# Query panels multiplied as plain float32 from their load buffers, and the latent's norm weights moved into two evacuations

**Profiler page.** The page is one execution under the profiler, slowest core; times in us unless marked ns, Lnnn a source line. Parts: engine busy times, 40 slices in busy tenths (PEclk is TensorE's granted clock), DMA queues, the critical chain, the costliest instruction groups (busy, mean ns, idle before and its releaser), DMA issues. The chain is left out here.

```text
span 424.5 us, 5200 instructions; the slowest of 8 cores (418.1 to 424.5 us)
## 1 busy us (share of the span) xinstructions
PE 363.6 (86%) x1870; PEld 305.5 (72%) x1870; DVE 304.6 (72%) x446; ACT 249.9 (59%) x369; POOL 35.7 (8%) x46
## 2 busy tenths in 40 slices
PE   0474999999999998878688899987958999999993
PEld 0363888899999995556476698875736888887882
DVE  1398869586988999754564433439588999998984
ACT  2666546446634536658585941446265988887771
POOL 0268000000200000000002510000000000000000
PEclk9966999999999999998696999999898999999998
DMA  8987899904599998886300006459654999999941
GB/s 203 333 293 249 251 268 350 321 24 148 176 318 321 326 315 262 254 276 208 98 2 0 0 2 200 198 168 361 234 212 125 281 323 341 336 337 314 339 196 51
DMA packets 26572, 95.64 MB, mean 225 GB/s; under 512 B 2801, under 2 KB 2801, under 8 KB 26546
## 3 DMA queue, kind: packets, MB, share of 16 engines
q1 hardware_dynamic: 26546, 95.31, 69.2%
HBM read 94.77 MB, written 0.52 MB: 224 GB/s over the span
## 5 line engine op out<-in xcount | busy, mean ns | idle before, releaser
L165 ACT ACTIVATE whi<-raw 128x1024 fp32r<-128x1024 f32 (+2 forms) x65 | 66.7, 1038 | 55.0 <-DMA raw<-in_panels 32.1
L172 DVE TENSOR_TENSOR wlo<-raw,whi 128x1024 fp32r<-128x1024 f32 (+2 forms) x65 | 77.3, 1200 | 22.0 <-ACT whi L165 21.6
L172 DVE TENSOR_TENSOR wlo<-xraw,whi 128x1024 fp32r<-128x1024 f32 x54 | 64.8, 1222 | 7.9 <-ACT whi L165 7.2
L187 PE MATMUL ps<-whi,uhi 128*128 128x296 f32 (+3 forms) x176 | 60.8, 345 | 7.2 <-DVE wlo L172 7.2
L165 ACT ACTIVATE whi<-xraw 128x1024 fp32r<-128x1024 f32 x54 | 56.3, 1058 | 15.2 <-PE ps L189 15.0
L188 PE MATMUL ps<-wlo,uhi 128*128 128x296 f32 (+3 forms) x176 | 59.5, 338 | 0.0
L189 PE MATMUL ps<-whi,ulo 128*128 128x296 f32 (+3 forms) x176 | 59.3, 337 | 0.0
L187 PEld LDWEIGHTS ps<-whi,uhi 128*128 128x128 f32 x176 | 33.3, 189 | 14.1 <-DVE wlo L172 10.9
L187 PE MATMUL ps<-uhi,whi 128*128 128x512 f32 (+1 forms) x96 | 35.1, 366 | 7.0 <-DVE ulo L498 7.0
L249 DVE SCALAR_TENSOR_TENSOR ada_raw<-ada_raw,csil 128x1024 f32<-128x1024 f32 x32 | 38.7, 1250 | 2.0 <-DMA ada_raw<-in_w_ada 2.0
L187 PE MATMUL ps<-whi,u2hi 128*128 128x512 f32 x88 | 36.3, 413 | 1.2 <-DVE u2lo L1270 0.7
(11 more groups left out here) (258 smaller groups left out, 684.1 us busy)
## 6 DMA issues: line engine op xcount, KB each, us to landing
raw<-in_panels SPq DMA_DIRECT2D x58, 512.0 KB, 7.4
xraw<-in_panels SPq DMA_DIRECT2D x54, 512.0 KB, 9.7
ada_raw<-in_w_ada SPq DMA_DIRECT2D x16, 1024.0 KB, 8.6
gsig<-in_w_ada SPq DMA_DIRECT2D x8, 1024.0 KB, 9.3
arena<-in_x SPq DMA_DIRECT2D x4, 1024.0 KB, 12.5
raw<-in_panels SPq DMA_DIRECT2D x4, 384.0 KB, 7.3
raw<-in_panels SPq DMA_DIRECT2D x3, 444.0 KB, 12.6
wuq<-in_w_uq SPq DMA_DIRECT2D x1, 768.0 KB
```

Source lines behind the costliest of these rows:

```text
L165: act.activation(m.whi[:, n % SLOTS, 0:width(n)], raw(m, n), ACT.Copy).then_inc(m.w_hi, 1)
L172: dve.tensor_tensor(m.wlo[:, n % SLOTS, 0:width(n)], raw(m, n), m.whi[:, n % SLOTS, 0:width(n)], ALU.subtract).then_inc(m.w_lo, 1)
L187: pe.matmul(out, lhs[0], rhs[0], start=start, stop=False)
```

**Starting point.**

| | before |
|---|---|
| median of 3 runs, us | 426.96 |
| the profiled execution, us | 426.26 |
| its span on the slowest core, us | 424.5 |
| PE / PEld / DVE / ACT / POOL busy, share of the span | 86% / 72% / 72% / 59% / 8% |
| HBM over the span | 224 GB/s |

**Task.**

```python
u = rmsnorm(h, g_mix) * (1.0 + sc1) + sh1            # sc1, sh1, ...: silu(c) @ w_ada + b_ada
z = u @ w_in
(qm, km, vm, om, ipre, fpre, q_lat, kv_lat, kr_raw, gate_m, gate_a) = split_cols(z, IN_SIZES)
qk = silu(causal_conv(concatenate([qm, km]), conv_w, conv_b))   # -> qm, km; qm is 512 wide
...                                                  # mLSTM on qm, km, vm -> y_m
cq = rmsnorm(q_lat, g_q_lat)
qa = (cq @ w_uq).reshape(B, S, A_HEADS, A_QK)
ckv = rmsnorm(kv_lat, g_kv_lat)                      # 128 features per row
kva = (ckv @ w_ukv).reshape(B, S, A_HEADS, A_NOPE + A_V)   # -> k_nope, va
...                                                  # attention -> y_a
h = h + gt1 * ((sigmoid(gate_m) * y_m + sigmoid(gate_a) * y_a) @ w_out)
...                                                  # FFN, final norm
```

**Change tried.** The four query panels are no longer split: TensorE multiplies them as plain float32 from the load buffers, with a float32 copy of the last 132 columns of u that GpSimd adds up from its two parts. A query panel's buffer comes free when TensorE has used it (`raw_used`), and the semaphores of the split panels count without these four (`nth`). The latent is scaled per row by ScalarE, and its norm weights are applied per feature where `qabs` and `olat` are evacuated.

```diff
+def whole(n):
+    return P_QM <= n < P_QL
+def nth(n):
+    return n if n < P_QL else n - (P_QL - P_QM)
 def load_panel(sp, m, n):
     last = n - RAW if n < P_BM + RAW else n - RAW - XRAW
     if last >= (0 if n < P_BM + RAW else P_BM):
-        sp.wait_ge(m.w_lo, last + 1)
+        if whole(last):
+            sp.wait_ge(m.raw_used, last - P_QM + 1)
+        else:
+            sp.wait_ge(m.w_lo, nth(last) + 1)
     sp.dma_start(raw(m, n), m.io.panels[n, :, 0:width(n)]).then_inc(m.raw_landed[raw_slot(n)[0]], 16)
...
+            pool.wait_ge(conv_acc, MH)
+            pool.tensor_tensor(u_late, uhi[:, :, S - HALO:S], ulo[:, :, S - HALO:S], ALU.add).then_inc(late_ready, 1)
...
-            high(P_QM, 2)
+            act.wait_ge(lat_rms, 1)
+            for t in range(NC):
+                act.activation(m.ckv[:, t, :], m.ckv[:, t, :], ACT.Copy, scale=m.stat[:, 3 * NC + t:3 * NC + t + 1])
...
-            low(P_QM, 2)
...
-            low(P_QM + 2, 1)
-
-            dve.wait_ge(lat_rms, 1)
-            for t in range(NC):
-                dve.scalar_tensor_tensor(out=m.ckv[:, t, :], in0=m.lat[:, t, 0:KVR], scalar=m.stat[:, 3 * NC + t:3 * NC + t + 1],
-                                         in1=m.rows[:, R_KV:R_KV + KVR], op0=ALU.mult, op1=ALU.mult)
...
-            low(P_QM + 3, 1)
...
+            pe.wait_ge(late_ready, 1)
             for j in range(4):
-                panel_ready(pe, m, P_QM + j)
+                slot, turns = raw_slot(P_QM + j)
+                pe.wait_ge(m.raw_landed[slot], 16 * (turns + 1))
+                w = kn(raw(m, P_QM + j), 2)
                 for t in range(MH):
                     if j == 0:
                         pe.wait_ge(v_drained, t + 1)
                     for k in range(2):
-                        w = [x[:, k, t * P:(t + 1) * P] for x in panel(m, P_QM + j, 2)]
-                        mm = product(pe, banks(m, t, HALO), w, u(2 * j + k, S - HALO, HALO), j + k == 0, j == 3 and k == 1)
-                mm.then_inc(m.w_used, 1)
+                        mm = pe.matmul(banks(m, t, HALO), w[:, k, t * P:(t + 1) * P], u_late[:, 2 * j + k, :], start=j + k == 0, stop=j == 3 and k == 1)
+                mm.then_inc(m.raw_used, 1)
...
-                act.activation(qabs[:, 4 * half:4 * half + 4, :], kn(banks(m, 6 + half), 4), ACT.Copy).then_inc(qabs_ready, 1)
+                act.activation(qabs[:, 4 * half:4 * half + 4, :], kn(banks(m, 6 + half), 4), ACT.Copy, scale=col(m, "g_kv")).then_inc(qabs_ready, 1)
...
-                act.activation(olat[:, g, :], banks(m, 6, 2 * P), ACT.Copy).then_inc(olat_ready, 1)
+                act.activation(olat[:, g, :], banks(m, 6, 2 * P), ACT.Copy, scale=col(m, "g_kv")).then_inc(olat_ready, 1)
...
-                dve.tensor_tensor(qabs_lo[:, c, :], kn(banks(m, 6 + half), 4), qabs[:, c, :], ALU.subtract).then_inc(qabs_split, 1)
+                dve.scalar_tensor_tensor(out=qabs_lo[:, c, :], in0=kn(banks(m, 6 + half), 4), scalar=col(m, "g_kv"), in1=qabs[:, c, :],
+                                         op0=ALU.mult, op1=ALU.subtract).then_inc(qabs_split, 1)
```

More of the change, by code:

```diff
@@ L63 @@
 for _name, _n in (("b_sh1", KT), ("b_sh2", KT), ("b_sc1", KT), ("b_sc2", KT), ("b_gt1", KT), ("b_gt2", KT), ("g_mix", KT), ("g_ffn", KT),
-                  ("conv_w", CONV * 2 * MH), ("conv_b", 2 * MH)):
+                  ("conv_w", CONV * 2 * MH), ("conv_b", 2 * MH), ("g_kv", 1)):
     COLS[_name] = (sum(n for _, n in COLS.values()), _n)
 NCOLS = sum(n for _, n in COLS.values())
-R_MH, R_Q, R_KV, R_BG = 0, MW, MW + QR, MW + QR + KVR
+R_MH, R_Q, R_BG = 0, MW, MW + QR
 NROWS = R_BG + 2 * MH
@@ L162, in split_hi @@
     act.wait_ge(m.raw_landed[raw_slot(n)[0]], 16 * (raw_slot(n)[1] + 1))
-    if n >= SLOTS:
-        act.wait_ge(m.w_used, n - SLOTS + 1)
-    act.activation(m.whi[:, n % SLOTS, 0:width(n)], raw(m, n), ACT.Copy).then_inc(m.w_hi, 1)
+    if nth(n) >= SLOTS:
+        act.wait_ge(m.w_used, nth(n) - SLOTS + 1)
+    act.activation(m.whi[:, nth(n) % SLOTS, 0:width(n)], raw(m, n), ACT.Copy).then_inc(m.w_hi, 1)
 def split_lo(dve, m, n):
[L169 to L172, removed]
+    dve.wait_ge(m.w_hi, nth(n) + 1)
+    if nth(n) >= SLOTS:
+        dve.wait_ge(m.w_used, nth(n) - SLOTS + 1)
+    dve.tensor_tensor(m.wlo[:, nth(n) % SLOTS, 0:width(n)], raw(m, n), m.whi[:, nth(n) % SLOTS, 0:width(n)],
                       ALU.subtract).then_inc(m.w_lo, 1)
 def panel(m, n, k):
-    return kn(m.whi[:, n % SLOTS, 0:width(n)], k), kn(m.wlo[:, n % SLOTS, 0:width(n)], k)
+    return kn(m.whi[:, nth(n) % SLOTS, 0:width(n)], k), kn(m.wlo[:, nth(n) % SLOTS, 0:width(n)], k)
 def panel_ready(pe, m, n):
-    pe.wait_ge(m.w_lo, n + 1)
+    pe.wait_ge(m.w_lo, nth(n) + 1)
 def product(pe, out, lhs, rhs, start, stop):
@@ L212, in stage_project @@
         rot = m.gos[:, :].rearrange("p (a t n) -> p a t n", a=4, t=NC)
+        flat = conv[:, :, :].rearrange("p s n -> p (s n)")
+        u_late, qin = kn(flat[:, 0:KT * HALO], KT), kn(flat[:, KT * HALO:(KT + MH) * HALO], MH)
         xs = kn(m.arena[:, 0:NC * D], NC)
@@ L230, in stage_project @@
         ql_sq, ql_rms = sem("ql_sq"), sem("ql_rms")
-        act_own = sem("act_own")
+        act_own, late_ready = sem("act_own"), sem("late_ready")
         block = ctx.enter_context(nc.Block("project"))
@@ L319, in _ @@
             pool.wait_ge(u_ready, KT)
+            pool.wait_ge(ulo_ready, KT)
             pool.memset(m.vaug[:, :, :, MD:VA], 1.0).then_inc(ready, 1)
             latent_scale()
+            pool.wait_ge(conv_acc, MH)
+            pool.tensor_tensor(u_late, uhi[:, :, S - HALO:S], ulo[:, :, S - HALO:S], ALU.add).then_inc(late_ready, 1)
             query_scale()
@@ L423, in _ @@
             act.activation(gt[:, :, :], gt[:, :, :], ACT.Ln, bias=1.0).then_inc(g_soft, 1)
-            high(P_QM, 2)
+            act.wait_ge(lat_rms, 1)
+            for t in range(NC):
+                act.activation(m.ckv[:, t, :], m.ckv[:, t, :], ACT.Copy, scale=m.stat[:, 3 * NC + t:3 * NC + t + 1])
             act.wait_ge(ang_ready, 1)
             act.activation(m.cs[:, :, :], ang[:, :, :], ACT.Sin).then_inc(sin_ready, 1)
-            high(P_QM + 2, 1)
             for t in range(NC):
                 values(t)
-            split_hi(act, m, P_QM + 3)
             high(P_QL, 2)
@@ L433, in _ @@
             high(P_G, 2)
-            act.wait_ge(m.w_used, P_QL + 2)
+            act.wait_ge(m.w_used, nth(P_QL + 2))
             act.activation(m.qlat[:, :], banks(m, 4, QR), ACT.Copy).then_inc(z_drained, 1)
@@ L439, in _ @@
             high(P_G + 2, 2)
-            act.wait_ge(m.w_used, P_OM + 4)
+            act.wait_ge(m.w_used, nth(P_OM + 4))
             act.activation(m.gos[:, :], banks(m, 5), ACT.Sigmoid).then_inc(z_drained, 1)
@@ L447, in _ @@
                     act.activation(m.qt[:, :, :], m.qt[:, :, :], ACT.Silu)
-                act.wait_ge(m.w_used, P_G + 4 * i + 4)
+                act.wait_ge(m.w_used, nth(P_G + 4 * i + 4))
                 act.activation(m.gsig[:, i * BANK:(i + 1) * BANK], banks(m, (6 + i) % 8), ACT.Sigmoid).then_inc(z_drained, 1)
@@ L600, in _ @@
             low(P_OM + 1, 3)
-            dve.wait_ge(m.w_used, P_QM + 4)
-            qin = kn(conv[:, 1, 0:MH * HALO], MH)
+            dve.wait_ge(m.raw_used, P_QL - P_QM)
             for t in range(MH):
@@ L1204, in _ @@
                     split_hi(act, m, n)
-                act.wait_ge(m.w_used, P_FI + 4 * i + 4)
+                act.wait_ge(m.w_used, nth(P_FI + 4 * i + 4))
                 if i >= 2:
@@ L1230, in _ @@
                 split_lo(dve, m, n)
-            dve.wait_ge(m.w_used, P_BM + 4)
+            dve.wait_ge(m.w_used, nth(P_BM + 4))
             own.then(dve.tensor_tensor(ym[:, :], banks(m, 2, D), m.gsig[:, 0:D], ALU.mult))
             split_lo(dve, m, P_OUT)
-            dve.wait_ge(m.w_used, P_BA + 4)
+            dve.wait_ge(m.w_used, nth(P_BA + 4))
             for half in HALVES:
@@ L1252, in residual @@
                 for half, c in enumerate(HALVES):
-                    dve.wait_ge(*((m.w_used, (P_FI, NPANEL)[i]) if half else (half_done, i + 1)))
+                    dve.wait_ge(*((m.w_used, nth((P_FI, NPANEL)[i])) if half else (half_done, i + 1)))
                     step(dve.tensor_tensor(ya[:, c], banks(m, 2, D)[:, c], g[:, c], ALU.mult))
@@ L1409, in program @@
         m.raw_landed = [nc.alloc_semaphore(f"raw_landed{s}") for s in range(RAW + XRAW)]
-        m.w_hi, m.w_lo, m.w_used = (nc.alloc_semaphore(n) for n in ("w_hi", "w_lo", "w_used"))
+        m.w_hi, m.w_lo, m.w_used, m.raw_used = (nc.alloc_semaphore(n) for n in ("w_hi", "w_lo", "w_used", "raw_used"))
         m.const, m.cols, m.ones = alloc("const", [P, NCONST]), alloc("cols", [P, NCOLS]), alloc("ones", [P, P])
@@ L1479 @@
     b = a["b_ada"].reshape(6, D)
-    cols = np.concatenate([*(per_feature(b[n]) for n in (0, 3, 1, 4, 2, 5)), per_feature(a["g_mix"]), per_feature(a["g_ffn"]), per_feature(a["conv_w"]), per_feature(a["conv_b"])], axis=1)
```

(3 more changed lines are left out.)

**Outcome.** Slower: a run takes 2.8% more time than it did.

The changed kernel takes 439.16 us (median of 4 runs, 437.56 to 439.82) where the kernel before takes 426.88 us beside it (426.17 to 428.65): ratio 1.0282, 95% interval 1.0248 to 1.0315, slower by about 12 us. The forecast was slower, 435.5 us with a range of 431.0 to 439.5 us.

What follows compares the result with a forecast made beforehand. TensorE was taken to bound until about 155 us, weight loads afterwards. TensorE's 3.3 us and VectorE's 7 us saved nothing; the load-queue wait moved the stage's end about 9 us: 435.5 us, 8 in 10 between 431.0 and 439.5 us.

Steps and rivals of the forecast that it cites:

- The main cause: Load queue: the first panel behind the query panels waits for TensorE's products, issuing at about 146.1 us, 18 us later.
- An idle DMA of about 12 us: Load queue: queued loads drain by some 134 us at about 331 GB/s, then the DMA stands idle about 12 us.
- late panels cannot be caught up: After the late panel ScalarE waits for almost every panel; four buffers in a ring give no way to catch up.
- the gain on TensorE is lost: Query products: 32 plain ones take about 7.4 us, freeing TensorE 3.3 us earlier, but this saves nothing.
- The delay was put at 9 us: The panel ScalarE awaited at 157.73 us lands near 166 to 167 us; the stage's end moves by about 9 us.
- VectorE's freed 7 us bind nothing: VectorE loses four panel splits and the latent's scaling, about 7 us beside TensorE's work, binding nothing there.
- The other side: Loads after 160 us run at full rate, recover all delay; TensorE's 3.3 us remain, 423.7 us; chance of faster 0.05.

**Why the prediction was right, and what it mis-sized.**

**The main cause.** Slower was forecast, for the reason that the runs confirm. The four query panels keep the only four load buffers until TensorE has used them, and the one load queue, which issues in order, stops from 126.6 to 144.7 us. From 134 to 145 us the DMA moved 17 GB/s instead of 330, 3.4 MB less, and the loads bound the rest of the stage. An idle DMA of about 12 us was forecast. Shown by runs: the kernel before with this wait added (and one split moved on VectorE) took 442.3 us beside 429.1 (1.031); the changed kernel with only four modulation pieces (1 MB pieces of w_ada) issued ahead of the waiting panel took 431.7 us (1.005 where the change alone is 1.028). So about 10 of the 12 us come from the order of the queue, most of all from the DMA time that it left idle.

**That late panels cannot be caught up: right.** The first product of the second stage came 11.7 us later (196.6 us before, 208.3 us after, medians of the eight cores), and the kernel's median is 12.3 us longer.

**That the gain on TensorE is lost: right.** The query products took 10.7 us as 96 float32r matmuls; as 32 plain products 7.4 us were forecast and 7.36 us measured. TensorE then stood idle for 13.8 us, so the 3.3 us bought nothing.

**The delay was put at 9 us and is 12: the term that was mis-sized.** I let the four panels and four modulation pieces that follow, 6.3 MB, run at 331 GB/s from 146.1 us as one unbroken stream, and had the last of these panels land near 166 to 167 us. ScalarE took it at 170.26 us, 12.5 us later than before. From 144.6 to 170.3 us the DMA moved 271 GB/s on average. It started slowly (128 GB/s from 145 to 150 us, while query panels gave their buffers back one by one). And the queue stopped a second time: piece 23 waited until 160.0 us for VectorE's sum over piece 20, which VectorE could begin only at 157.6 us, 10.8 us after that piece's issue; the panel behind it went out at 160.4 us though its buffer had been free since about 150 us. This second stop left no DMA time idle (busy share 0.98, 292 GB/s from 150 to 160 us); it put the awaited panel late among the others. I had seen the first stop and not this one. How the missing 3 us divide between the slow start and the second stop, no run shows. The measured 439.16 us lies just below the top of the range, 439.5 us, so the range held it only narrowly.

**That VectorE's freed 7 us bind nothing: nearly right, for the part that was tested.** The kernel before with the latent's part alone, some 2 of these 7 us, measured 426.8 us beside 429.1, 0.9961 of the time before (0.9931 to 0.9991). Its query products start 1.9 us earlier than before (142.2 and 144.0 us, medians of the eight cores; 142.4 in the changed kernel), but its second stage does not (198.1 and 196.6 us), so where the 1.7 us would lie stays open. The four panel splits were not taken away by themselves.

**The other side, that the loads after 160 us make up all of the delay, did not happen.** These loads were freed of competing pieces, but four buffers in a ring move one panel per split: 265, 234 and 288 GB/s in the three stretches of 10 us after 170 us, where the kernel before had 262, 249 and 270 from 160 to 190 us.

**The clock after the gap.** TensorE had no products from 150.0 to 163.8 us. Its granted clock was 0.50, the level of 1.2 GHz, from 160 to 168.2 us and 1.00 from 168.4 us on, and the query-latent products came 0.21 us apart where they came 0.12 us apart before. The Trainium skill, "TensorE: Matmul & The Clock Gate", section "What's actually happening", says that an idle array falls to 1.2 GHz and comes back to 2.4 GHz with work; the trace agrees in both levels. The low clock cost little here: 21 of the 24 matmuls at the longer spacing make about 2 us, after which TensorE still waited 0.61 and 1.73 us for the next two panels.

**Left open.** Half a per cent remains when the pieces are issued first (1.0052), and also with VectorE's sums moved ahead of the splits (1.0058 against before). I had thought this was VectorE's order; it isn't. The hold of the buffers is the likely rest, by elimination only; in the run with the pieces first TensorE's granted clock was 0.54 from 154 to 160 us, and no run parts the two.

**What to carry to other kernels.**

Taking work away from the engines can lengthen the life of a buffer: ask of every operation that goes who gives the buffer back now, and when. In a queue that issues in order, a wait for one buffer holds up every transfer behind it, so look at what else it would have moved meanwhile; here 4 MB of pieces stood behind one panel, though their own buffers came free up to 14 us earlier (130.9 to 142.6 us in the run that issued them first, where the panel went out at 144.4). The DMA share of the stretch before the delay shows the loss, not that of the stretch in which the engines wait. The Trainium skill, "DMA: Bandwidth & Descriptors", section "Rules for kernel authors", advises to issue a DMA early and wait for it late, so that its fixed setup cost overlaps with work. The run with the pieces issued first agrees that early pays, with 280 GB/s where the change had 17 and some 10 us regained; what came back there is DMA time that had stood idle.

**What was not expected of the hardware.**

In the burst after the gap, up to 148.64 us, transfers took longer the later they were issued. The first panel, issued at 144.66 us, was taken 3.9 us later. The 1 MB piece issued at 146.84 us could be summed only from 157.61 us, 10.8 us later, and the one issued at 148.64 us only from 165.86 us, 17.2 us later; on the page before, the medians of such pieces are 8.6 and 9.3 us from issue to landing. After an idle stretch many waiting transfers go out together, and the one that the next wait hangs on need not be quick.
